# Four second-layer pieces with one 512-column group, and moved sample-state work, in a two-layer hybrid decoder step

**Profiler page.** One profiled execution on the slowest core, in us unless ns is written; L12 is line 12 of the kernel. 1 busy time (PEld: TensorE's weight loads), 2 busy tenths in 40 slices (PEclk: granted clock), 3 DMA queues, 4 the chain that ended last, 5 costly groups with the idle time before them and its releaser, 6 DMA issues.

```text
span 1549.6 us, 29684 instructions; the slowest of 8 cores (1529.2 to 1549.6 us)
## 1 busy us (share of the span) xinstructions
PE 1459.0 (94%) x9434; PEld 885.9 (57%) x9434; DVE 981.5 (63%) x2124; ACT 633.3 (41%) x1316; POOL 287.6 (19%) x432
## 2 busy tenths in 40 slices
PE   5688989999999999799999999999998999989997
PEld 4455656567665655456656665656555555545554
DVE  3885768688784754656778675767666764643213
ACT  2232425345443533434435434425336244444343
POOL 5212211121111122211211111111112111112111
PEclk9677889999999999999999999999999999999999
DMA  9978889966797679999755598555567665579982
GB/s 170 187 125 124 165 138 222 174 95 135 126 223 131 124 107 164 172 215 227 146 92 127 103 213 177 114 82 124 82 150 194 119 124 83 105 149 213 141 128 77
DMA packets 168345, 223.33 MB, mean 144 GB/s; under 512 B 7070, under 2 KB 141442, under 8 KB 168194
## 3 DMA queue, kind: packets, MB, share of 16 engines
q0 software_dynamic: 135232, 131.09, 58.7%
q1 hardware_dynamic: 32962, 90.34, 18.2%
HBM read 309.68 MB, written 42.80 MB: 227 GB/s over the span
## 4 chain that ended last, share of the span: by engine, by line
PE 79%; DVE 7%; issue 6%; DMA 4%; ACT 2%; POOL 1%; DVEq 0%; ACTq 0%; POOLq 0%; SPq 0%
PE ps L1016 28%; PE ps L1001 26%; PE ps L727 11%; PE ps L930 8%; PE ps L781 3%; DMA Win<-w_in 2%; DVE acc L1349 2%; PE ps L836 1%; DVE xn L1362 1%; DMA hd<-uv 1%; DVE XF L1557 1%; PE ps L914 1%; DMA XM<-xin 0%; DVE th L1445 0%; ACT rlt L1259 0%
## 5 line engine op out<-in xcount | busy, mean ns | idle before, releaser
L1001 PE MATMUL ps<-h2T,W 128*128 128x384 bf16 (+1 forms) x3328 | 511.0, 309 | 6.8 <-ACT rlt L1234 6.7
L1016 PE MATMUL ps<-W,aT 128*128 128x512 bf16 x2176 | 498.7, 384 | 7.1 <-DVE XF L1557 5.8
L1001 PEld LDWEIGHTS ps<-h2T,W 128*128 128x128 bf16 x3328 | 325.1, 99 | 162.0 <-issue 15.8
L1349 DVE SCALAR_TENSOR_TENSOR acc<-G,cA,acc 128x256 f32<-128x256 f32 x960 | 402.6, 479 | 0.3
L1557 DVE TENSOR_TENSOR XF<-ps,XF 128x512 f32<-128x512 f32 x272 | 187.7, 690 | 289.6 <-PE ps L1016 289.0
L1016 PEld LDWEIGHTS ps<-W,aT 128*128 128x128 bf16 x2176 | 212.4, 99 | 251.7 <-issue 29.6
L1234 ACT ACTIVATE rlt<-ps 128x384 bf16<-128x384 f32 (+1 forms) x416 | 187.0, 450 | 367.1 <-PE ps L1001 365.2
L1717 POOL DMA_DIRECT2D W<-w_ff x224 | 171.0, 766 | 793.0 <-PE ps L1016 434.4
L727 PE MATMUL ps<-hT,Win 128*128 128x256 bf16 (+1 forms) x2016 | 239.3, 275 | 9.3 <-DMA Win<-w_in 4.6
L727 PEld LDWEIGHTS ps<-hT,Win 128*128 128x128 bf16 x2016 | 193.3, 100 | 53.1 <-issue 14.7
L1249 ACT ACTIVATE aT<-rlt 128x384 bf16<-128x384 bf16 (+1 forms) x416 | 194.8, 475 | 0.0
(11 more groups left out here) (125 smaller groups left out, 730.3 us busy)
## 6 DMA issues: line engine op xcount, KB each, us to landing
W<-w_ff POOLq DMA_DIRECT2D x224, 512.0 KB, 8.9
XF<-xm SPq DMA_DIRECT2D x32, 512.0 KB, 12.4
xm<-XM SPq DMA_DIRECT2D x15, 1024.0 KB, 4.5
xf<-XF SPq DMA_DIRECT2D x17, 512.0 KB, 8.9
y<-XF SPq DMA_DIRECT2D x17, 512.0 KB, 2.7
XM<-xin SPq DMA_DIRECT2D x8, 1024.0 KB, 9.7
XM<-xf SPq DMA_DIRECT2D x8, 1024.0 KB, 9.0
hd<-uv SPq DMA_DIRECT2D x11, 512.0 KB, 8.4
```

The lines of the kernel that those rows point to most:

```text
L1001: ins = pe.matmul(ps[u % 2][:, 0:n], lhsT=W[uh][:, c, hc % 4 * 128:(hc % 4 + 1) * 128], rhs=h2T[:, t0:t0 + n_t, c, :], start=(c == 0), sto ...
L1016: ins = pe.matmul(ps[2 + u % 2][:], lhsT=aT[:, c, t * 128:(t + 1) * 128], rhs=W[2 + half][:, c, :], start=(c == 0), stop=(c == 7))
L1349: ins = dve.scalar_tensor_tensor(out=dst, in0=src, scalar=bcw(l, k, c), in1=dst, op0=ALU.mult, op1=ALU.add)
```

**Old kernel.**

| | before |
|---|---|
| time, median of 3 runs | 1545.47 us (1544.66 to 1546.53) |
| the profiled execution's own time | 1551.22 us |
| its span on the slowest core | 1549.6 us |
| spans of the 8 cores | 1529.2 to 1549.6 us |
| TensorE matmul (PE) busy | 1459.0 us, 94% |
| VectorE (DVE) busy | 981.5 us, 63% |
| ScalarE (ACT) busy | 633.3 us, 41% |
| moved by DMA | 223.33 MB, mean 144 GB/s |

**Task.**

```python
h = rmsnorm(x, norm1_g[l])
z = h @ w_in                                   # 1024 -> 2304
za_u, za_v, zb_a, zb_g, zc_b, zc_c, zc_x = split(z)
u = gelu(za_u);  v = layernorm(gelu(za_v), a_ln_g, a_ln_b)
ya = u * spatial(v, tril(ws), bias)            # chunks of 128, 8 heads
glu = zb_a * sigmoid(zb_g)
yb = silu(layernorm(causal_dwconv(concat(hist_b, glu), 31 taps) + b))
yc = zc_b * causal_dwconv(concat(hist_c, zc_c * zc_x), 3 taps)
x = x + concat(ya, yb, yc) @ w_out             # 1024 -> 1024
h = rmsnorm(x, norm2_g[l])
x = x + square(relu(h @ w_ff1[l])) @ w_ff2[l]  # 1024 -> 4096 -> 1024
# after both layers: y = rmsnorm(x, norm_f_g)
# also returned: last 30 GLU rows and last 2 rows of zc_c * zc_x
# per sequence, and v of the sample tokens
```

**Modification.**

- Layer 2's MLP runs in four pieces of 4, 4, 4 and 5 tiles, not three of 6, 6 and 5, and the windows of the pieces behind m = 9 are set anew.
- A piece of four tiles (one in layer 1, three in layer 2) has one group of 512 columns for the first matmul, not two of 256. The relu buffer is then used as two slots of 512 columns, not three of 384.
- In the sample iterations the PSUM places of the two prompt-state transposes are apart, so the second has no wait for the first one's copy; the sample-state transposes and their copies stand behind the MLP units of position D; and the three VectorE operations of the `v` output (`vout`) and its store stand later.

```diff
-PIECES = [(0, 0, 2), (0, 2, 4), (0, 6, 6), (0, 12, 5), (1, 0, 6), (1, 6, 6), (1, 12, 5)]
+PIECES = [(0, 0, 2), (0, 2, 4), (0, 6, 6), (0, 12, 5), (1, 0, 4), (1, 4, 4), (1, 8, 4), (1, 12, 5)]
-WINDOW = [((1, "A6"), (3, "A8")), ((3, "A9"), (6, "A8")), ((6, "A9"), (9, "A8")), ((9, "A9"), (12, "A8")), ((12, "A9"), (15, "A8")),
-          ((15, "A9"), (18, "N2"))]
+WINDOW = [((1, "A6"), (3, "A8")), ((3, "A9"), (6, "A8")), ((6, "A9"), (9, "A8")), ((9, "A9"), (11, "A8")), ((11, "A9"), (13, "A8")),
+          ((13, "A9"), (15, "A8")), ((15, "A9"), (18, "N2"))]
...
 def groups1(k):
-    return [(0, n)] if n <= 2 else [(0, (n + 1) // 2), ((n + 1) // 2, n // 2)]
+    return [(0, n)] if n in (2, 4) else [(0, (n + 1) // 2), ((n + 1) // 2, n // 2)]
+def rl_depth(k):
+    return (2, 512) if NTF[k] == 4 else (3, 384)
...
 # TensorE, prompt_states
-                pe.wait_ge(S.a_sp8, 2 * l + 1)
-                    ins = pe.transpose(ps[4][0:2, c * 128:(c + 1) * 128], CX[:, c, 256:258], ident[:])
+                    ins = pe.transpose(ps[4][0:2, 256 + c * 128:384 + c * 128], CX[:, c, 256:258], ident[:])
 # TensorE, the iteration
                 wo(m)
+                units(units_at(m, "D"))
                 if isamp(m):
                     states(m)
-                units(units_at(m, "D"))
 # ScalarE: states(m) keeps the four copies into tcp and th; the evictions become states_out(m)
                 if isamp(m):
                     states(m)
                 units(units_at(m, "D"))
+                if isamp(m):
+                    states_out(m)
                 n2s(m)
 # ScalarE, f1
-                    act.wait_ge(S.a_f, u - 2)
+                    act.wait_ge(S.a_f, max(u - rl_depth(k)[0] + 1, b1(k)))
 # VectorE: the v output leaves vnorm(m) (position A7) and becomes vout(m)
-                for pos in ("A1", "A2"):
-                    units(units_at(m, pos), m)
-                    even(m, pos)
+                units(units_at(m, "A1"), m)
+                even(m, "A1")
+                if isamp(m):
+                    vout(m)
+                units(units_at(m, "A2"), m)
+                even(m, "A2")
```

More of the change, by code:

```diff
@@ L336, in build_nc @@
         ps = [es.enter_context(nc.psum_tensor("ps%d" % i, [128, 512], F32)) for i in range(8)]
-        rl = [rlt[:, i * 384:(i + 1) * 384] for i in range(3)]
         junk = rlt[:, 0:D]
@@ L401, in bank_wo, with rl @@
             return i if m == 0 else 4 + i
+        def rl(k, u):
+            n, w = rl_depth(k)
+            return rlt[:, u % n * w:(u % n + 1) * w]
         def xmix(m, tt):
@@ L686, in sync_engine @@
                     load_gb(1, 1)
-                for pos in ("N2", "A5", "A6", "A7", "A8"):
+                for pos in ("N2", "A5", "A6", "A7", "A8", "A9", "B", "N1", "A1"):
                     units(units_at(m, pos))
@@ L691, in sync_engine @@
                     sp.dma_start(out=vs_o[ly(m), :, :], in_=gv[:, 1, :]).then_inc(S.ovs, 16)
-                for pos in ("A9", "B", "N1", "A1", "A2"):
-                    units(units_at(m, pos))
+                units(units_at(m, "A2"))
                 if m == 0:
@@ L1192, in prompt_states @@
                 act.wait_ge(S.p_nt, NC(qn1(min(m + 1, NM - 1)) + 1))
-                act.wait_ge(S.p_sp8, 2 * l + 1)
+                act.wait_ge(S.p_sp8, 2 * l + 2)
                 act.activation(out=xnf[0:30, 0:256], in_=ps[4][0:30, 0:256], func=AF.Copy, scale=0.5).then_inc(S.a_sp8, 1)
-                act.wait_ge(S.p_sp8, 2 * l + 2)
-                act.activation(out=xnf[0:2, 256:512], in_=ps[4][0:2, 0:256], func=AF.Copy).then_inc(S.a_sp8, 1)
+                act.activation(out=xnf[0:2, 256:512], in_=ps[4][0:2, 256:512], func=AF.Copy).then_inc(S.a_sp8, 1)
             def states(m):
-                n = NSS * ly(m)
                 act.wait_ge(S.p_yb, 2 * (m + 1))
@@ L1207, in states, with states_out @@
                     act.activation(out=q3([tcp, th][c][:, 480:512]), in_=CXS[:, c, :, 8:10], func=AF.Copy).then_inc(S.a_sc, 1)
+            def states_out(m):
+                n = NSS * ly(m)
                 for s4 in range(4):
@@ L1230, in f1 @@
                 if u >= 3:
-                    act.wait_ge(S.a_f, u - 2)
+                    act.wait_ge(S.a_f, max(u - rl_depth(k)[0] + 1, b1(k)))
                 if b == 0 and i < 3 and finals(k, 0) > 0:
                     act.wait_ge(S.a_zs, finals(k, 0))
-                act.activation(out=rl[u % 3][:, :n], in_=ps[u % 2][:, :n], func=AF.Relu).then_inc(S.a_rl, 1)
+                act.activation(out=rl(k, u)[:, :n], in_=ps[u % 2][:, :n], func=AF.Relu).then_inc(S.a_rl, 1)
                 if i > 0:
@@ L1248, in square @@
                 act.wait_ge(S.a_rl, u + 1)
-                act.activation(out=aT[:, hc, t0 * 128:(t0 + n_t) * 128], in_=rl[u % 3][:, :128 * n_t], func=AF.Square).then_inc(S.a_f, 1)
+                act.activation(out=aT[:, hc, t0 * 128:(t0 + n_t) * 128], in_=rl(k, u)[:, :128 * n_t], func=AF.Square).then_inc(S.a_f, 1)
             def final_sq(k, t):
@@ L1456, in vnorm, with vout @@
                                       op0=ALU.subtract, op1=ALU.mult).then_inc(S.d_vn, 1)
[L1457 to L1466, removed]
+            def vout(m):
+                l = ly(m)
+                x = XM[m % 2][:, 1, :]
+                dve.tensor_scalar(out=gv[:, 1, :], in0=gv[:, 0, :], scalar1=vst[:, 0, 6:7], scalar2=vst[:, 0, 9:10],
+                                  op0=ALU.subtract, op1=ALU.mult).then_inc(S.d_vo, 1)
+                dve.wait_ge(S.lnl, 32 * (l + 1))
+                dve.wait_ge(S.d_vo, 3 * l + 1)
+                dve.tensor_tensor(out=gv[:, 1, :], in0=gv[:, 1, :], in1=x[:, 0:512], op=ALU.mult).then_inc(S.d_vo, 1)
+                dve.wait_ge(S.d_vo, 3 * l + 2)
+                dve.tensor_tensor(out=gv[:, 1, :], in0=gv[:, 1, :], in1=x[:, 512:1024], op=ALU.add).then_inc(S.d_vo, 1)
             def yc(m):
```

**Estimate beforehand.** The prediction took TensorE, busy 94% of the span after the start, to set the time. It summed 1545.5 - 9 + 17, shaded towards no change, to 1551 us, 8 in 10 between 1539 and 1562.

**Outcome.** New time over old: 1.0569, so slower.

The changed kernel takes 1637.85 us (median of 5), against 1546.53 us for the kernel before on the same chip (median of 5). In some executions of either kernel one die ran at a lower clock than the other; the ratios leave those out, and what is left, 1631.92 to 1637.85 us against 1544.66 to 1548.99 us, gives a ratio of 1.0569, 95% interval 1.054 to 1.0597, some 88 us more.

What follows compares the result with a forecast made beforehand.

Steps and rivals of the forecast that it cites:

- Fewer units carry fewer taps, and the last sample iteration has less filler: Four-tile pieces: VectorE keeps taps for an iteration's end; last sample iteration has a third less filler; cost about 3 us.
- The first second-matmul unit of a block needs the very last relu and square: New block ends: TensorE waits an estimated 1.6 us at about 8 of 16, 3 have a short transpose; about 14 us.
- The extra load of the weights and the extra piece boundary are hidden: Layer 2's added piece: one more boundary and 4 more weight blocks add DMA, assumed hidden, so no cost.
- The sample iterations gain about 9 us with the work saved by the wider group: Two sample iterations: state-copy waits (3.7 us), prompt-state wait (2.7 us) and slow matmuls go; with the work term about 9 us.
- 512 matmuls fewer are worth almost nothing: Four-tile pieces' matmuls on TensorE: the lower matmul count by itself was claimed to save almost nothing.
- 1 us for the wider group: All four four-tile pieces: one group of 512 columns in place of two of 256 saves about 1 us.
- The strongest way to a faster end: Block ends: relu and square waits fall under mixer work, only sample gains remain, about 1538 us; faster given 0.27.

**Why the prediction was wrong.**

The direction was right and the size was not: 1551 us was forecast, no more than 1562, and 1637.85 us came. The main cause is the convolution's taps on VectorE. VectorE takes three of an iteration's 62 taps behind each first-matmul unit (one hidden tile of 128 against a group of tiles) and one behind each second-matmul unit (one tile by 512 output columns). One group of 512 columns halves the first-matmul units. A block of a four-tile piece carried 16 x 3 + 8 = 56 taps and now carries 8 x 3 + 8 = 32. The piece of layer 1 is spread over three iterations of 62 taps, so it carries 4 x 32 / 3 = 43 per iteration where it carried 75. The rest piles up ahead of the transposes, and TensorE waited for VectorE 40.9 us in nine places, against 2.6 us before. With six taps behind each 512-column unit and nothing else changed, the kernel got 42 us faster (its ratio to the kernel before went from 1.0569 to 1.0298). That is shown, and it is nearly half of the 88 us. The wait itself fell by 34.9 us; TensorE's median busy time fell by 9 us too, and behind the longest wait matmuls ran at a lower clock (16 of them took 5.49 us and not 3.63, at a granted clock of 0.66). The forecast priced waits by their length alone.

Point by point:

- *Fewer units carry fewer taps, and the last sample iteration has less filler: about 3 us.* This is the main step that failed. The mechanism was named and the size was off by a factor of more than ten, 42 us. The forecast took the shortfall as small without counting taps per iteration; the division above would have given 19 taps short per iteration in layer 1, at 0.48 us each. In layer 2, where a four-tile piece mostly runs through two iterations (64 taps for 62), the waits are 2.6 to 4.0 us in each of five places, one of them (4.0 us) in the last sample iteration.
- *The first second-matmul unit of a block needs the very last relu and square: 1.6 us at each of 8 block ends, less at 3, about 14 us.* Right in kind, and right in the number of full waits; too small in size: TensorE waited 24.3 us in 17 places (1.1 us in one before). Eight block ends waited 2.03 or 2.04 us, not 1.6, and the other eight, of which the forecast priced three, 0.29 to 1.14 us each. The relu of the last unit is followed by the square of the unit before it, which the estimate left out (a relu then two squares, 0.60 and 1.14 us). With the taps set right, splitting that one wait into eight, each just before the matmul that reads the square, gave 21.5 us back.
- *The extra load of the weights and the extra piece boundary are hidden.* Wrong, and put at nothing without a reason: the second step that failed. With the two waits above taken out, going back to 6, 6 and 5 tiles was worth about 16 us (ratio 1.0159 to 1.0054, the second without an interval), a few of which belong to the one group, since 6 and 5 tiles have two. With two groups everywhere, the smaller pieces cost some 36 us over the sample changes alone (ratio 1.0021 to 1.0253). Part of the 16 us is seen: TensorE's wait for VectorE's additions to the rows falls from 8.9 to 2.6 us. The rest was not traced to one wait.
- *The sample iterations gain about 9 us with the work saved by the wider group.* The waits went as said, and the matmuls behind the states were at full pace again (16 of 384 columns in 2.76 us, 3.91 before). But the sample changes alone left the time as it was (ratio 1.0021, 0.9988 to 1.0055). Behind the sample iteration TensorE came some 3 us sooner to the first block of the next MLP piece, the last of layer 1 (53.7 us from the start of the output projection to the wait in the changed kernel, 57.1 us to the same matmuls before), and waited there for its weights: 13.6 us on the slowest core of the kernel with the sample changes alone, 19.4 us on the profiled core of the changed one. The changed kernel asked for them 35 us ahead of their use, as before (36 us), in a stretch where DMA is full, and the MLP weight loads of the last 110 us up to there took a median of 35.0 us to land, where it was 21.0 us before. That the earlier demand meets the loads of layer 2's projections is argued from this, not shown by a run that takes those loads away.
- *512 matmuls fewer are worth almost nothing.* Right: with the waits for taps and squares taken out, TensorE's median busy time is 1442 us, against 1443 us before. The forecast's 1 us for the wider group is not what its own rates give, 0.005 ns a column over 524,288 columns or 2.6 us, but that changes little.
- *The strongest way to a faster end, relu and square hidden under mixer work, 1538 us.* It did not happen: each of the 16 new block ends has a wait.

The sum by the runs: taps 42 us, squares 21.5 us, smaller pieces 16 us, and 8 us that stay with all three taken out, of which the sample changes' own ratio gives 3 us, inside its interval. The shares hold for this order of taking the parts out. Added in the other order, the smaller pieces cost 36 us with two groups, and the one group 49 us on top of them.

**What to carry to other kernels.**

Where one engine's work is handed out by counting another engine's instructions, changing the size of those instructions changes the hand-out: count what is handed out per iteration before and after, not only the work. A wider tile also takes away the slack between producer and consumer at the end of a block; let the consumer wait for each part just before it reads it. And where a wait is taken away next to a stretch with full DMA, look at what the engine asks for next: it may wait there instead.

**What the runs showed of the hardware.**

VectorE did not use its idle time for taps that stood further back in its queue. In the changed kernel it idled 0.99 and 0.64 us ahead of two additions that waited for TensorE, while 28 taps that needed nothing from TensorE stood behind them; those then ran for 11.16 us with TensorE waiting. The Trainium skill's page "TensorE: Matmul & The Clock Gate" (Architectural detail: the array is 16× 32×32, not 1× 128×128) calls the queues of ScalarE and VectorE strict FIFO; by these rows the trace agrees.

Two matmuls of 256 columns are nearly as fast as one of 512 in an unbroken row (0.44 against 0.435 ns a column), and over a whole stretch too. While layer 2's mixer ran, TensorE was busy for 694.8 us with first matmuls by 256 columns in layer 2's four-tile pieces, and for 691.1 us with 512, for the same work. The lines of the first matmuls alone differ by more, 213.1 against 205.4 us, but such sums count the overlap where one row of matmuls follows another: in the kernel before, a row of 5.40 us from 715.81 us is followed by the next at 721.05 us.

Behind the two longest waits of TensorE the matmuls ran at a lower clock. After 12.20 us the granted clock was 0.66 over the next 7 us, and after 19.38 us it was 0.63 over the next 6 us, where 16 matmuls of 384 columns took 4.54 us, not 2.76.
